# Scaled-row form with 24 dense keys: tokens innermost in the one-hots, a sixth second-table row, other slots

## The diff under test

Several small matrices (`RDIAG`, `YB`, `LE` to `NONES`, `BX`, `RS`, `AMB`) now lie in one tile `MATRICES`, whose first 2,048 columns become buffer 7 of the `v` rows from row 8 on, and the kept gates move to columns behind it. The two further `v` buffers (in `HT`) join at row 155 instead of 160. The softmax sums of the first block's head pairs 1 to 3 stand at picks 26, 34, 42 instead of 22, 30, 38. The one-hot matrices are laid out with the 16 tokens innermost; for that ScalarE writes the index row once as `IOTA_T`, repeated for each token, and TensorE reads its operands with a step of 16 elements. The 16 groups of gates stand beside picks 121 to 150 instead of 121 to 156, and the dense `v` steps beside 152 to 232 instead of 158 to 232.

```diff
...
-TURNED_ROOM, TOKEN_ROOM, ONE_HOT_ROOM = 8, 156, 160
+MATRIX_ROOM = 8
+TURNED_ROOM, TOKEN_ROOM, ONE_HOT_ROOM = 8, 156, 155
...
-G_AT = spread(GROUPS, 121, 156)
-V_AT = spread(V_STEPS, 158, 232)
+G_AT = spread(GROUPS, 121, 150)
+V_AT = spread(V_STEPS, 152, 232)
...
-V_INTO, V_LANDINGS, V_BEFORE = ring(N_PICKS - 4, SECOND_ROWS, ((ONE_HOT_ROOM, 5), (ONE_HOT_ROOM + 1, 6)))
+V_INTO, V_LANDINGS, V_BEFORE = ring(N_PICKS - 4, SECOND_ROWS, ((MATRIX_ROOM, 7), (ONE_HOT_ROOM, 5), (ONE_HOT_ROOM + 1, 6)))
...
-        RDIAG = sb("RDIAG", [P, MT, P])
-        YB = sb("YB", [P, 2, T])
+        MATRICES = sb("MATRICES", [P, 2432])
-        LE = sb("LE", [P, P])
-        GT = sb("GT", [P, P])
-        ONES = sb("ONES", [P, P])
-        NTRI = sb("NTRI", [P, P])
-        NONES = sb("NONES", [P, P])
+        RDIAG = MATRICES[:, 0:256].rearrange("p (m t) -> p m t", m=MT)
+        YB = MATRICES[:, 256:768].rearrange("p (b t) -> p b t", b=2)
+        LE, GT, ONES, NTRI, NONES = (MATRICES[:, 768 + P * i:768 + P * (i + 1)] for i in range(5))
+        BX, RS, AMB = MATRICES[:, 1408:1664], MATRICES[:, 1664:1920], MATRICES[:, 1920:2432]
...
-        BX = sb("BX", [P, 256])
-        AMB = sb("AMB", [P, 512])
-        RS = sb("RS", [P, T])
...
-            u_row0 u_row1 u_row2 u_row3 v_row0 v_row1 v_row2 v_row3 v_row4 u_row4 u_row5 v_row5 v_row6
+            u_row0 u_row1 u_row2 u_row3 v_row0 v_row1 v_row2 v_row3 v_row4 u_row4 u_row5 v_row5 v_row6 v_row7
...
-        KEPT_GATE = AMB[:, 0:256]
+        KEPT_GATE = AMB[:, 256:512]
...
-        OH2 = one_hot[:, 0:4096].rearrange("p (b t n) -> p b t n", b=2, n=P)
+        OH2 = one_hot[:, 0:4096].rearrange("p (b n t) -> p b n t", b=2, n=P)
-        OH1 = one_hot[:, 4096:4096 + 8 * IN_GROUP * DENSE].rearrange("p (b k t n) -> p b k t n", b=2, k=4, n=DENSE)
+        OH1 = one_hot[:, 4096:4096 + 8 * IN_GROUP * DENSE].rearrange("p (b k n t) -> p b k n t", b=2, k=4, n=DENSE)
-        I1T, I2T, IOTA_B = g_bf[:, 2816:3072], g_bf[:, 3072:3328], g_bf[:, 3328:3456]
+        I1T, I2T = g_bf[:, 2816:3072], g_bf[:, 3072:3328]
+        IOTA_T = WORK[:, 0:1024].bitcast(BF16).rearrange("p (n t) -> p n t", t=IN_GROUP)
...
+            if b == 7:
+                return MATRICES[:, 0:D]
...
-                        pool.wait_ge(s["g_g"], GROUPS + 1)
+                        if V_INTO[v] != 7:
+                            pool.wait_ge(s["g_g"], GROUPS + 1)
...
+                act.activation(IOTA_T, IOTA.unsqueeze(2).broadcast_to([P, P, IN_GROUP]), ACT.Copy).then_inc(s["d_tc"], 1)
...
-                dve.wait_ge(s["d_tc"], HT_STEPS + U_STEPS + 3)
-                link(dve.tensor_copy(IOTA_B, IOTA))
+                dve.wait_ge(s["d_tc"], HT_STEPS + U_STEPS + 4)
...
-                    return view[:, ts].unsqueeze(2).broadcast_to([P, IN_GROUP, n])
+                    return view[:, ts].unsqueeze(1).broadcast_to([P, n, IN_GROUP])
-                    return IOTA_B[:, P - n:P].unsqueeze(1).broadcast_to([P, IN_GROUP, n])
+                    return IOTA_T[:, P - n:P, :]
...
-                i = step_at(n, 22, 8, 3)
+                i = step_at(n, 26, 8, 3)
...
-                        ins = mm(dst, OH2[:, g % 2, t, :], OH1[:, g % 2, k, t, :], k == 0, k == 2)
+                        ins = mm(dst, OH2[:, g % 2, :, t], OH1[:, g % 2, k, :, t], k == 0, k == 2)
```

## What the kernel has to compute

```python
def peer(h, wq, k1, k2, u, v):
    q = (t @ wq).reshape(T, PEER_HEADS, 2, PEER_KEY_DIM // 2)
    s1 = jnp.einsum('thd,hnd->thn', q[:, :, 0], k1)
    s2 = jnp.einsum('thd,hnd->thn', q[:, :, 1], k2)
    v1, i1 = lax.top_k(s1, PEER_TOPK)
    v2, i2 = lax.top_k(s2, PEER_TOPK)
    cand = v1[..., :, None] + v2[..., None, :]
    ...
    sc, pos = lax.top_k(cand, PEER_TOPK)
    idx = jnp.take_along_axis(cand_idx, pos, axis=-1)    # i1 * 128 + i2
    g = jax.nn.softmax(sc, axis=-1)
    def block(args):
        act = jax.nn.gelu(jnp.einsum('thkd,td->thk', u[ib], tb), approximate=False)
        return jnp.einsum('thk,thkd->td', gb * act, v[ib])
```

## Where the time went without the edit

| what | value |
|---|---|
| time, median of 3 runs | 2828.34 us (2824.01 to 2829.59) |
| the profiled execution | 2828.64 us, span 2826.8 us |
| PE busy | 2479.4 us (88%) |
| DVE busy | 1726.8 us (61%) |
| ACT busy | 1440.8 us (51%) |
| POOL busy | 953.4 us (34%) |
| DMA | 736.79 MB, mean 261 GB/s |

### One profiled run, no edit

One profiled execution on the slowest core, in us unless ns is written; L12 is line 12 of the kernel. 1 busy time (PEld: TensorE's weight loads), 2 busy tenths in 40 slices (PEclk: granted clock), 3 DMA queues, 4 the chain that ended last, 5 costly groups with the idle time before them and its releaser, 6 DMA issues.

```text
span 2826.8 us, 38722 instructions
## 1 busy us (share of the span) xinstructions
PE 2479.4 (88%) x15677; PEld 2131.5 (75%) x15677; DVE 1726.8 (61%) x2444; ACT 1440.8 (51%) x1732; POOL 953.4 (34%) x731
## 2 busy tenths in 40 slices
PE   8999999999999999999999577787877667888876
PEld 7877898888888788778889567677766656666663
DVE  4767564555456555567547868776445994444456
ACT  5567565544776454455554455454554444434344
POOL 6013150000000000431002646565543886444354
PEclk9999999999999999999999889988999889999998
DMA  7544404555445536334455999999998999999997
GB/s 237 184 147 152 135 16 147 163 197 194 149 134 181 176 127 223 134 120 149 154 174 207 384 360 366 411 394 395 393 407 356 360 373 410 417 414 410 392 385 300
DMA packets 214274, 736.79 MB, mean 261 GB/s; under 512 B 29544, under 2 KB 33860, under 8 KB 159364
## 3 DMA queue, kind: packets, MB, share of 16 engines
q0 software_dynamic: 74400, 443.45, 39.6%
q1 hardware_dynamic: 139696, 290.87, 29.8%
HBM read 825.87 MB, written 2.10 MB: 293 GB/s over the span
## 4 chain that ended last, share of the span: by engine, by line
DMA 26%; PE 23%; DVE 10%; issue 3%; ACT 3%; POOL 3%; POOLq 0%; DVEq 0%; ACTq 0%
PE bank L2294 19%; DMA VROW<-in_peer_v_dram,WORK 12%; DMA UROW<-in_peer_u_dram,WORK 10%; DVE CONSTS L2233 5%; DMA BIG<-in_peer_u_dram,WORK 3%; PE bank L2949 3%; ACT VROW L1382 1%; POOL VROW L720 1%; DVE HT L2189 1%; POOL UROW L712 1%; DMA UROW<-in_peer_v_dram,WORK 1%; DVE BIG L1791 0%; DVE WL L1491 0%; DVE HT L2192 0%; POOL BIG L712 0%
## 5 line engine op out<-in xcount | busy, mean ns | idle before, releaser
L2294 PE MATMUL bank<-HX,WH 128*128 128x512 f32 (+1 forms) x2784 | 759.8, 345 | 12.0 <-issue 4.8
L2949 PE MATMUL bank<-ID,VROW 128*128 128x128 f32 x3520 | 486.8, 298 | 266.5 <-ACT VROW L1382 266.4
L1382 ACT ACTIVATE VROW<-VROW,WORK 128x2048 f32<-128x2048 f32 x220 | 439.7, 2001 | 467.7 <-DMA VROW<-in_peer_v_dram,WORK 457.3
L2949 PEld LDWEIGHTS bank<-ID,VROW 128*128 128x128 f32 x3520 | 437.0, 154 | 315.7 <-ACT VROW L1382 307.7
L2233 DVE CUSTOM_DVE_ANT_0 CONSTS<-UROW,BIG 128x2048 bf16<-128x2048 f32 x192 | 440.3, 2293 | 295.6 <-DMA UROW<-in_peer_u_dram,WORK 281.5
L2294 PE MATMUL bank<-HX,WL 128*128 128x256 f32 x2128 | 595.8, 280 | 0.0
L2294 PEld LDWEIGHTS bank<-HX,WH 128*128 128x128 f32 x2784 | 480.0, 189 | 84.5 <-issue 16.9
L1497 DVE TENSOR_TENSOR WL<-RAW,WH 128x1024 fp32r<-128x1024 f32 (+2 forms) x261 | 305.4, 1180 | 298.5 <-ACT WH L849 297.7
L2294 PE MATMUL bank<-WH,HX 128*128 128x512 f32 (+1 forms) x1472 | 452.5, 390 | 3.9 <-ACT BIG L792 2.5
L720 POOL DMA_INDIRECT VROW<-in_peer_v_dram,WORK x225 | 333.3, 1481 | 215.5 <-PE bank L2949 102.6
L2294 PEld LDWEIGHTS bank<-HX,WL 128*128 128x128 f32 x2128 | 402.4, 189 | 0.1
(11 more groups left out here) (403 smaller groups left out, 2811.0 us busy)
## 6 DMA issues: line engine op xcount, KB each, us to landing
RAW<-in_w_in_odd_dram SPq DMA_DIRECT2D x64, 1024.0 KB, 5.5
RAW<-in_w_in_even_dram SPq DMA_DIRECT2D x48, 1024.0 KB, 5.1
RAW<-in_w_in_dram SPq DMA_DIRECT2D x44, 1024.0 KB, 5.0
DROW<-in_peer_u_dram SPq DMA_DIRECT2D x48, 512.0 KB, 7.9
DROW<-in_peer_v_dram SPq DMA_DIRECT2D x48, 512.0 KB, 7.9
RAW<-in_w_out_even_dram SPq DMA_DIRECT2D x16, 1024.0 KB, 5.1
RAW<-in_w_out_odd_dram SPq DMA_DIRECT2D x16, 1024.0 KB, 5.1
RAW<-in_w_out_dram SPq DMA_DIRECT2D x16, 1024.0 KB, 5.0
```

The source lines that it names most:

```text
L1382: act.activation(v_buffer(n), v_buffer(n), ACT.Copy, scale=COEF[:, n:n + 1])\
L2294: return pe.matmul(dst, lhsT, rhs, start=start, stop=stop, skip_group_check=True)
L2949: ins = pe.matmul(bank[c // 4][:, c % 4 * P:(c % 4 + 1) * P], v_buffer(n)[:, c * P:(c + 1) * P], ID[:, :], start=pick == 0 and c % 4 == 0, ...
```

## Forecast, written ahead of the run

The prediction took transfers to set most of the gathered-rows stage, with VectorE holding them back at the start and during the gate sums. From 2828 us it took 13 and 6 us, giving 2809 us, range 2794 to 2823 us.

## Timing with the edit

The kernel now needs 0.79% less time.

The changed kernel takes 2805.53 us (median of 4 runs, 2803.79 to 2808.39) against 2828.97 us (2824.01 to 2830.11) of the kernel before, run beside it: 23.4 us less, a ratio of 0.9921 with a 95% interval of 0.9904 to 0.9939. The profiled execution took 2807.05 us, its span is 2805.3 us.

The account below looks back on a forecast made before the run.

Parts of the forecast that it names:

- What bounds: Last 1,290 us, gathered rows: transfers mostly set the pace at 417 GB/s, falling short at the start and during gate sums.
- The one-hots at half their time: Gate stage: with tokens innermost, VectorE's 70 us of one-hot instructions and narrow compares fall to 35 us.
- 13 us from the gate stage: Gate stage: of the 35 us saved on VectorE, 13 us come back as kernel time.
- the ceiling: Gate stage, 2176 to 2326 us: 150 us at 364 instead of 417 GB/s give back at most 19 us.
- 29 slots instead of 35 that pack the gates' work closer: Gate stage: 29 slots for 35 pack VectorE's remaining work closer, so not all 35 us come back; no own size.
- 6 us from the start: Start of gathered rows: VectorE's 24.9 us of waits for exponentials mostly go; 6 us taken, 10 us at most.
- The sixth buffer: Start of gathered rows: counted with the sums four picks later towards removing the exponential waits, without its own size.
- The way to be slower: Gate stage: TensorE's strided products rise from 22.2 to 106 us, ending near 2851 us; chance of slower 0.08.

## Afterwards

### Why the prediction was right, and what it missed

The forecast was 2809 us (2794 to 2823), 19 us less; measured are 2805.5 us, 23.4 us less. The main cause of the gain is that the gathers of expert rows were kept back twice by VectorE: near the start by its wait for exponentials, during which it freed no `u` buffer, and while the dense keys' gates were made by one-hot work that filled it, during which GpSimd took 2.05 and 2.14 us to issue a gather of a `v` and a `u` row. Removing the first alone, with three softmax sums four picks later, gave 7.2 us (2819.4 against 2826.6 us). Removing the second alone, with the 16 tokens innermost in the one-hot matrices, gave 8.1 us (2818.6 us) and issues of 1.62 and 1.88 us. Both together, with all but the sixth buffer, gave 15.3 us (2810.7 against 2826.1 us).

- **What bounds.** The forecast had transfers set the pace, and VectorE hold them in two stretches, at the start and while the gates are made. That was right. The stretch from 1600 us, which holds the longest wait, went from 374 to 415 GB/s, the gate windows from 364 and 369 to 391 and 399 GB/s, with the same 736.79 MB moved. How VectorE held them in the gate stage was left open, and it was not by its buffers: from 2200 to 2320 us GpSimd waited for a buffer 0.6 us in all at most, and spent its time issuing.
- **The one-hots at half their time.** The one-hot instructions were expected to fall from 70 to 35 us of VectorE; they fell to 39.4 us (19.5 + 14.3 + 5.6). The term was a little too large since only the part that grows with length halves. Between the 2,048 and the 384 elements of the two shapes it went from 1.04 ns an element (2285 - 553 over 1,664) to 0.52 ns (1218 - 353), while about 0.15 us an instruction stayed. The rule of the Trainium skill (VectorE: DVE Perf Modes, "What auto-detection actually checks"), two elements a cycle for 16-bit operands at unit step, agrees with this trace: the rate doubled when the operands' inner step became one element, with type and count unchanged.
- **13 us from the gate stage.** This term was too large: the layout alone gave 8.1 us, layout and slots 8.4 us. The step that failed is the ceiling: the forecast let 150 us rise from 364 towards 417 GB/s, but the relieved windows moved about 391 to 399 GB/s, and the stretch from 2140 to 2200 us, in which the stage begins, did not rise with the layout alone (335 and 336 GB/s). In the relieved windows VectorE still works 42 to 51 of 60 us, and GpSimd still issues back to back, at 1.58 and 1.99 us a gather, where 23 gathers of the window from 2380 us took 1.04 us each in the kernel before.
- **29 slots instead of 35 that pack the gates' work closer.** They neither cost nor gave anything that can be measured: 2818.3 us with the layout and the slots, 2818.6 us with the layout.
- **6 us from the start.** The later sums alone gave 7.2 us. That the term came out near is in part luck: it was sized on the 60 us from 1540 us, at 350 GB/s, and these stayed at 347 GB/s. The longest wait, 12.7 us, ends at 1644.6 us, and the gain came in the stretch from 1600 us. The step also put two things together, sums four picks later and a sixth `v` buffer, that have different effects. The buffer alone left the wait at 23.9 us and gained nothing (2825.8 against 2826.6 us).
- **The sixth buffer.** As a term of its own it was missing. Beside the other parts the kernel with it gains 23.4 us, without it 15.3 us; by their times the two are 5.2 us apart (2805.5 and 2810.7 us). A probable cause is that GpSimd issues both streams in one order, so a full set of `v` buffers also holds back the next `u` row. Without the buffer it stood 142.6 us waiting for TensorE ahead of gathers into `VROW`, with it 9.5 us. But the buffer alone moved that wait in the same way (102.6 to 2.5 us) and gained nothing; there the gate stage had none of it to remove (0.6 us), while beside the other parts it had 13.2 us. That this wait is what the gain is was not tried by itself, and the two ratios' intervals overlap; so this part stays likely, not shown. That the sum came out near the measurement owes something to it: a gate term some 5 us too large made up in part for what the buffer may have added.
- **The way to be slower.** The forecast feared that TensorE's operands, read at a step of 16 elements, would lose their pace. They did cost TensorE: 768 products went from 22.2 to 51.1 us, 67 ns each instead of 29 ns by these sums, well short of the 138 ns feared. That its idle time takes them in was right as far as the total goes, with TensorE busy 53.1 instead of 37.6 of 60 us in the gate window; but TensorE now makes up 26% of the chain of waits there (15.3 + 10.9), and VectorE waits 18.1 us for its products, so part of the relief of VectorE went to it.

The later sums work through a chain that the kernel before shows (chain of waits, 1580 to 1680 us: start, length, what):

```profile
1623.20 17.23 DMA VROW<-in_peer_v_dram,WORK
...
1642.96 1.28 ACT L1311
...
1645.46 2.29 DVE CONSTS L2233
```

ScalarE computes the exponentials (after the table load of line 1311, 1.28 us) behind the rows that it scales, and those were still being gathered (17.23 us). VectorE's timeline at that place (start, length, line, operation, and the idle time before it):

```profile
1627.84 2.29 DVE L2233 CUSTOM_DVE_ANT_0 CONSTS<-UROW,BIG 128x2048 bf16<-128x2048 f32 x1 [1.13 <-DMA UROW<-in_peer_u_dram,WORK]
...
1644.59 0.19 DVE L2130 TENSOR_REDUCE SM<-WORK 128x2 f32<-128x32 f32 x1 [12.73 <-ACT WORK L1311]
...
1645.46 2.29 DVE L2233 CUSTOM_DVE_ANT_0 CONSTS<-BIG 128x2048 bf16<-128x2048 f32 x1
```

Between two `u` rows VectorE stood 12.73 us for the exponentials, and no `u` buffer was freed meanwhile. GpSimd's next gather of a `u` row waited for it, 11.92 us (its timeline, in the same form):

```profile
1648.55 0.98 POOL L712 DMA_INDIRECT BIG<-in_peer_u_dram,WORK  x1 [11.92 <-DVE WORK L2233]
```

Four picks later the exponentials are there: the changed kernel's waits at the start have no line for them.

### What to carry to other kernels

Where transfers limit a stage, look for stretches in which they fall below their best rate and ask which engine's wait or fullness holds them. Look at the issuing engine first: if it waits for buffers, ask who frees them late; if it issues back to back, as GpSimd did in the gate stage, ask what makes an issue long. The lost bytes divided by the best rate reachable there, not the best rate anywhere, size the gain. A further buffer is worth nothing while the wait it removes only turns into the next one. Here it seemed to be worth something once the other waits were gone, which is likely and not shown, so a buffer is best judged last. For 16-bit two-source operations put the dimension innermost along which every operand advances by one element, and look at what the new layout does to the engine that reads the result.

### What the runs showed of the hardware

- TensorE's products with bf16 operands read at a step of 16 elements: 768 of them take 51.1 us against 22.2 us with adjacent elements. The records of their weight loads (least, median, longest ns) before:

```profile
L2294 PEld LDWEIGHTS bank<-HT x720: 94/96/152, 2180.6 to 2323.5; 128*128 128x128 bf16 x180
```

and after:

```profile
L2294 PEld LDWEIGHTS bank<-HT x751: 142/170/187, 2169.8 to 2302.5; 128*128 128x128 bf16 x188
```

The median weight load goes from 96 to 170 ns. The Trainium skill (SBUF — State Buffer, "Door 1: The DMA port swizzle") describes 16-byte lines: consecutive accesses to one line run at the full rate, and each access that crosses to a new line pays. The trace agrees in direction: at a step of 16 bf16 elements, where each access is in a new line, the products take 2.3 times as long. The mean granted clock is 0.83 of full speed in the two gate windows (2200 and 2260 us) before, and 0.83 and 0.77 after, too little for such a factor. The weights' step and that of the other operand were not tried apart.
- GpSimd's indirect gathers took longer to issue where VectorE was busier. In the gate stage of the kernel before, with VectorE at 59.5 of 60 us, 26 took 52.4 us, 2.0 us each; in the window from 2380 us, with VectorE at 25.6 us, 23 took 24.0 us, 1.04 us each. The new layout of the one-hots alone, which leaves GpSimd's program as it was, brought VectorE to 52.0 and 45.2 of 60 us and the gathers to 1.70 and 1.50 us each (51.0 us for 30, 39.0 us for 26). That layout changed the work of VectorE and of TensorE, and TensorE became the busier for it, so it is VectorE's work that most likely lengthens an issue; by what path is not shown.
